# Routed expert stages: the identity products that bring x into PSUM, placed behind the rank and count products

**Profile.** The page is one execution under the profiler, slowest core; times in us unless marked ns, Lnnn a source line. Parts: engine busy times, 40 slices in busy tenths (PEclk is TensorE's granted clock), DMA queues, the critical chain, the costliest instruction groups (busy, mean ns, idle before and its releaser), DMA issues. The chain is left out here.

```text
span 2164.9 us, 28578 instructions
## 1 busy us (share of the span) xinstructions
PE 1949.5 (90%) x11305; PEld 1005.1 (46%) x11305; DVE 541.3 (25%) x1220; ACT 347.2 (16%) x787; POOL 2.2 (0%) x7
## 2 busy tenths in 40 slices
PE   6896899999988799899999988599998999999886
PEld 1342555544444345555544444255553655544443
DVE  2142512211112222512221112223461311111112
ACT  1141111000000123211000000114321211111111
POOL 0000000000000000000000000000000000000000
PEclk9998899999999899899999999799999899999999
DMA  8846889999999774789999999542327699999996
GB/s 324 310 153 227 347 366 428 426 430 429 427 430 426 282 291 163 313 371 427 427 430 427 428 430 426 160 150 84 117 78 276 280 427 426 428 430 428 429 429 252
DMA packets 130142, 732.33 MB, mean 338 GB/s; under 512 B 18713, under 2 KB 26748, under 8 KB 80790
## 3 DMA queue, kind: packets, MB, share of 16 engines
q1 hardware_dynamic: 130046, 731.29, 82.8%
q10 hardware_dynamic: 24, 0.02, 0.0%
HBM read 730.20 MB, written 4.23 MB: 339 GB/s over the span
## 5 line engine op out<-in xcount | busy, mean ns | idle before, releaser
L253 PE MATMUL psum<-arena,norm_w 128*64 128x256 f32 x6144 | 701.9, 381 | 45.6 <-DMA arena<-in_moe_w_dram 30.0
L253 PEld LDWEIGHTS psum<-arena,norm_w 128*64 128x64 f32 x6144 | 432.2, 136 | 313.7 <-issue 53.2
L284 PE MATMUL psum<-arena,hT 128*64 128x512 f32 x1536 | 349.5, 596 | 29.7 <-DMA arena<-in_moe_w_dram 18.4
L359 DVE TENSOR_TENSOR hT<-psum,arena 64x512 f32<-64x512 f32 x128 | 88.2, 689 | 517.1 <-PE psum L284 516.2
L284 PEld LDWEIGHTS psum<-arena,hT 128*64 128x64 f32 x1536 | 106.4, 136 | 238.8 <-issue 216.2
L397 ACT ACTIVATE hT<-psum 128x256 f32<-128x256 f32 x96 | 36.9, 384 | 998.2 <-PE psum L253 998.2
L304 PE MATMUL psum<-hT 128*128 128x512 f32 x384 | 177.6, 605 | 7.7 <-DVE hT L359 6.0
L2028 PE MATMUL psum<-arena,hT 128*128 128x512 f32 (+1 forms) x352 | 155.2, 592 | 0.0
L304 PEld LDWEIGHTS psum<-hT 128*128 128x128 f32 x384 | 69.0, 189 | 97.9 <-issue 85.1
L545 DVE COPY hT<-psum 128x256 f32<-128x256 f32 x96 | 40.8, 425 | 260.6 <-PE psum L272 260.6
L2028 PEld LDWEIGHTS psum<-arena,hT 128*128 128x128 f32 x352 | 66.1, 194 | 69.2 <-issue 67.0
(11 more groups left out here) (385 smaller groups left out, 1216.7 us busy)
## 6 DMA issues: line engine op xcount, KB each, us to landing
arena<-in_moe_w_dram SPq DMA_DIRECT2D x192, 2048.0 KB, 35.6
arena<-in_w_gate_dram SPq DMA_DIRECT2D x32, 2048.0 KB, 31.2
arena<-in_w_up_dram SPq DMA_DIRECT2D x32, 2048.0 KB, 32.0
arena<-in_w_down_dram SPq DMA_DIRECT2D x32, 2048.0 KB, 31.0
arena<-in_ada_w_dram SPq DMA_DIRECT2D x24, 2048.0 KB
arena<-in_w_in_dram SPq DMA_DIRECT2D x10, 2048.0 KB, 7.7
arena<-in_odd_w_in_dram SPq DMA_DIRECT2D x6, 2048.0 KB
arena<-in_even_w_in_dram SPq DMA_DIRECT2D x4, 2048.0 KB, 13.6
```

The costliest lines, as they stand in the source:

```text
L253: m = nc.tensor.matmul(out[64 * half:64 * half + 64, :], xw[:, u, c, :], w[:, c, half * HALF:(half + 1) * HALF], start=(c == 0), stop=(c = ...
L284: m = nc.tensor.matmul(bank_Y[64 * half:64 * half + 64, :], hTs[:, k % 2, (k // 2) * 64:(k // 2) * 64 + 64], experts.slots[slot][2][:, k, ...
L359: return nc.vector.tensor_tensor(y[BLOCK * u:BLOCK * (u + 1), half, :], bank_Y[rows, :], gate2[rows, half * 512:half * 512 + 512], ALU.mult)
```

**Old kernel.**

- median of 3 runs: 2166.08 us (2165.8 to 2170.53)
- profiled execution: time, span: 2167.05 us, 2164.9 us
- granted TensorE clock, mean of the span: 0.965
- TensorE busy / VectorE / ScalarE: 90% / 25% / 16%
- DMA share and rate, 330 to 400 us (inside the first expert loop): 1.01, 428 GB/s
- DMA share and rate, 400 to 700 us: 1.01, 428 GB/s
- identity products (line 227), all three stages: x24, 592/879/1201 ns min/median/max

**Task.**

```python
g_sel = argmax(xt @ w_group + b_group)                 # one of 4 groups
e_in  = (xt @ w_expert + b_expert) of that group       # 8 experts
top_v, top_i = lax.top_k(e_in, 2)
gate = p_g * softmax(top_v)
# each token's row goes to its two experts:
y   = (silu(xr @ w1[e]) * (xr @ w3[e])) @ w2[e]
x   = x + gate2 * segment_sum(y * gate)                # residual (no gate2 in the third)
```

**Patch.** The four identity matmuls go from behind the logits to behind the rank and count products, just ahead of the wait for the selection matrix. No instruction is added or removed.

```diff
             m.then_inc(logits_done, 1)
 
-            for b in range(4):
-                nc.tensor.matmul(bank_acc[b][:, :], ident[:, :], x[:, b // 2, (b % 2) * 512:(b % 2) * 512 + 512], start=True, stop=True)
-
             for n in range(2):
                 pe.wait_ge(picked, n + 1)
                 nc.tensor.matmul(PLACE, tri[:, :], picks[:, n], start=(n == 0), stop=False)
...
                     m = nc.tensor.matmul(out, square[:, :], moving[n], start=(n == 0), stop=(n == 1))
             m.then_inc(counted, 1)
+
+            for b in range(4):
+                nc.tensor.matmul(bank_acc[b][:, :], ident[:, :], x[:, b // 2, (b % 2) * 512:(b % 2) * 512 + 512], start=True, stop=True)
 
             pe.wait_ge(sel_built, 1)
```

**After the run.** The edit cost 0.87% of the run time.

The changed kernel takes 2186.76 us (2185.37 to 2187.11, 4 runs) beside 2167.11 us before (2165.8 to 2170.53, 4 runs): a ratio of 1.0087, interval 1.007 to 1.0104. The profiled execution took 2186.68 us with a span of 2184.5 us, 19.6 us more than the span of before.

What follows compares the result with a forecast made beforehand. The TensorE-VectorE chain before each expert loop was taken to bound the gather's start: 262.4 + 2.6 + 5.3 gives 270.3 us against 265.3, about 4.8 us a stage, 14 us for three; predicted 2180 us, range 2172 to 2190.

Steps and rivals of the forecast that it cites:

- the DMA stands still until the first expert products free a slot: Before each expert loop: DMA share 0.00 from 265 to 273 us, so a first-expert delay moves the stage's end equally.
- The slack in the expert loop: Expert loop: waits for weights absorb a late start, giving 2167 us; chance of the same time 0.05.
- the counts begin about 0.5 us earlier: Before the gather: first rank pair runs early, saving at most 0.7 of 1.3 us; counts start at 262.4, before 262.87.
- take 2.6 us: Counts before the gather: 12 passes at the lower clock level, 0.22 us a pass, about 2.6 us.
- the identity products 5.3 us behind them: Between counts and gather: identity products take 5.3 us if the clock rises within them as before the change.
- 270.3 less 265.3: First stage's gather start: 262.4 + 2.6 + 5.3 gives 270.3 us after the change, against 265.3 us before.
- the 0.2 us that the forecast read as the price of the old place: Behind the logits: identity products cost about 0.2 us there, as the second pick releases the first rank product.
- a clock that is high throughout: Chain before the gather: identity products 3.5 us, counts 1.7; loss 2.2 us a stage, 6.6 in all, 2172.7 us.

**Why the prediction was right.**

The changed kernel is slower because its gather starts about 5 us later in each of three expert stages: 20.1 to 21.2 us behind the first logits product instead of 15.2 to 15.8 us, 15.4 us in all. That delay passes whole to the end.

**Which way, and that it is not absorbed.** The forecast said that the DMA stands still until the first expert products free a slot, so a late gather delays the end by as much. That held. With the identity products issued twice in a row at the new place, the stretches ahead of the gathers grew by 27.0 us over the kernel before and the span by 27.7 us. The slack in the expert loop that the forecast named as the strongest way to no slowdown is not there.

**The terms of the sum.** The forecast had the counts begin about 0.5 us earlier, take 2.6 us, and the identity products 5.3 us behind them. Its own sum, 270.3 less 265.3, is 5.0 us a stage and 15 in all; it wrote 4.8 and 14. In the first stage the counts began 12.9 us behind the logits' start instead of 13.4, so 0.5 us were won; in the other two it was 12.9 instead of 12.8, so nothing was, and the 0.2 us that the forecast read as the price of the old place was 0.5 us in one stage and none in the others. The counts took 2.56 us and the identity products 4.95 us, together 7.5 us to the gather, where it had been 2.4 us from the first count (265.31 less 262.87). That makes 4.6 us. The second stage lost 6.0 us and the third 4.8 us: there the identity products took 5.70 and 4.60 us at a mean clock of 0.61 and 0.76, beside 0.70 in the first.

**Place and clock.** The forecast took both as costs, and both were shown apart. With the identity products left at the old place and issued again at the new one, TensorE was busy during the picks: the counts took 1.34 us, the second issue 3.49 us, the stretches from logits to gather grew by 7.4 us, and the kernel took 2175.7 us beside 2169.5 us. That is the price of the place, about 2.4 us a stage: 3.49 us of products less the 0.9 us or so in which TensorE had waited for the selection. The forecast had 2.2 us a stage and 6.6 in all for a clock that is high throughout. The other 8 us of the 15.4 are the clock's: it was at 0.50 through the picks, ranks and counts. With the identity products taken off TensorE altogether and x put into the banks by ScalarE (in that kernel x did not reach the output as it should), nothing stood ahead of the gather, yet the gather started about as late as before and took 8.5 us instead of 7.2 in the first stage, and the kernel took 2175.6 us. So the identity products did two things in their old place: their own work, in time that TensorE mostly had to wait anyway, and raising the clock before the ranks and counts came.

The Trainium skill says in TensorE: Matmul & The Clock Gate, part 1, that the throttled level is the default and activity releases it. The traces agree in part: after the change the clock was at 0.50 from 256.0 to 264.6 us, where TensorE was busy for 4.74 of 8.60 us, and at 1.00 behind the identity products. But in the logits of the kernel before, from 250.0 to 256.0 us, it was at 0.50 although TensorE was busy all the while.

**The size.** 14 us were forecast. The median rose by 19.7 us in the first comparison and by 14.4 us in a second one, with 5 runs of the changed kernel beside 17 of the kernel before. The first trace had 3.1 us more in the last mixer and a last down product of 5.35 us instead of 3.65; the second trace of the same code had neither beyond 0.4 us. In the long product the clock was 0.68 in the mean, in the short one 1.00. The kernel before with extra products ahead of the logits had the long one as well, so it is not of the change; what brings it on is open. Without these 5 us the first comparison would come to some 15 us as well (an estimate: 19.7 less 3.1 and 1.8).

**What the forecast did not ask.** It priced the lower level in the counts and in part of the identity products, but not whether the level could be held by work ahead of them. With TensorE kept busy up to and through the logits, which then ran in 3.5 to 4.8 us instead of 6.6, the level still fell during the idle picks, and the new order cost 14.8 us against the old order with the same extra products.

**Better kernels than either.** The old order with extra products in TensorE's waits ahead of the logits took 2161.7 us beside 2168.9 us; three identity products at the old place and one at the new took 2166.0 us beside 2168.9 us.

**What to carry to other kernels.**

Work that hides in one engine's wait is free only there: before moving it, look which wait the new place has, here 0.9 us for 3.5 us of products. Such filler can also be what keeps TensorE's clock up for the chain behind it, so read the granted clock of the steps that follow as well as their order. Where the queue of loads stands still until a chain ends, a microsecond more in the chain can be a microsecond of the kernel, once for each stage (here 27.0 us more in the chains made the span 27.7 us longer).

**What the runs showed of the hardware that was not expected.**

The clock held its high level after the work had thinned out, and then fell in the midst of dense work. With the gaps ahead of the logits filled in part it was at 1.00 from 246.0 to 250.0 us, though TensorE was busy for only 0.37 us of the first 2.4, and at 0.55 in the mean from 250.0 to 252.0 us, though TensorE was then busy without a break. The last down product, too, ran at 0.68 in three of ten traces and at 1.00 in the others, behind the same code.

When ScalarE had written x into the banks and products followed that only accumulate, the output was not that of x plus products. The Trainium skill, in PSUM — Partial Sum Buffer, the four PSUM rules, says that writes of VectorE and ScalarE do not set the bits that make a product accumulate, so that a product may overwrite them. The run fits that with a relative error of 1.41 in the output, but it does not show the cause: no run here looked at the bits themselves or tried another explanation.
